# Latent-attention scores of two heads at once: 64 rows in pairs, then rotary parts in four tiles of 32 rows

**Trace summary.** How to read it: one execution, slowest core, us unless ns; L and a number is a source line. 1 busy time by engine, 2 the same in 40 slices (tenths; PEclk the granted TensorE clock), 3 DMA queues, 4 the chain that set the end, 5 groups by cost and what they waited for, 6 DMA issues and landing times.

```text
span 2200.8 us, 35090 instructions
## 1 busy us (share of the span) xinstructions
PE 2001.4 (91%) x12392; PEld 1063.3 (48%) x12392; DVE 1102.1 (50%) x2291; ACT 543.5 (25%) x1010; POOL 226.2 (10%) x311
## 2 busy tenths in 40 slices
PE   5999988999999779999699999799999996999992
PEld 3555545666666533333155555456666663333330
DVE  3545556666666442323135554666666664323224
ACT  0212123343444211111111111334444441111110
POOL 0000001111111111111000000011111111112110
PEclk9999999999999989999899999899999997999996
DMA  6011031311121479999721210332111116999986
GB/s 246 39 38 56 21 134 49 116 58 57 65 68 48 178 293 403 383 405 393 290 98 73 91 62 19 125 125 76 58 57 57 57 56 261 361 396 396 390 342 265
DMA packets 90488, 368.97 MB, mean 168 GB/s; under 512 B 14208, under 2 KB 15488, under 8 KB 71936
## 3 DMA queue, kind: packets, MB, share of 16 engines
q1 hardware_dynamic: 71936, 312.47, 37.2%
q0 software_dynamic: 13824, 33.58, 3.9%
q10 hardware_dynamic: 4608, 21.37, 2.4%
HBM read 321.23 MB, written 62.91 MB: 175 GB/s over the span
## 4 chain that ended last, share of the span: by engine, by line
PE 70%; issue 11%; DMA 8%; DVE 8%; ACT 1%; POOL 1%; SPq 0%; DVEq 0%; POOLq 0%; ACTq 0%
PE PS L712 17%; PE PS L1006 11%; PE PS L904 9%; DMA work<-h_dram,work 6%; PE PS L1022 6%; PE PS L832 5%; PE PS L854 3%; PE PS L722 3%; PE PS L835 3%; PE PS L867 2%; PE PB L845 2%; PE PA L845 1%; DVE work L1512 1%; DMA qreg<-y_dram 1%; PE PA L995 1%
## 5 line engine op out<-in xcount | busy, mean ns | idle before, releaser
L1006 PE MATMUL PS<-wreg,work 128*32 128x512 f32 x1920 | 284.5, 596 | 0.0
L1307 DVE COPY work<-PB 128x512 f32<-128x512 f32 (+1 forms) x232 | 157.2, 678 | 245.5 <-PE PB L769 103.1
L712 PE MATMUL PS<-wreg 128*128 128x512 f32 (+2 forms) x640 | 237.9, 525 | 1.8 <-ACT wreg L1098 1.8
L904 PE MATMUL PS<-wreg,work 128*128 128x512 f32 x512 | 227.5, 598 | 0.7
L1006 PE MATMUL PS<-qreg,work 128*32 128x512 f32 x1152 | 227.7, 597 | 0.0
L1512 DVE CUSTOM_DVE_ANT_0 work<-PS,wreg 128x1024 f32<-128x1024 f32 x128 | 152.5, 1220 | 94.5 <-PE PS L832 94.3
L1167 ACT ACTIVATE work<-work,mn 128x1024 f32<-128x1024 f32 x128 | 146.8, 1148 | 183.7 <-DVE mn L1512 181.8
L712 PE MATMUL PS<-wreg,work 128*128 128x512 f32 (+2 forms) x480 | 178.3, 524 | 0.0
L712 PEld LDWEIGHTS PS<-wreg 128*128 128x128 f32 x640 | 118.6, 190 | 102.7 <-issue 88.0
L1006 PEld LDWEIGHTS PS<-wreg,work 128*32 128x32 f32 x1920 | 75.4, 110 | 174.1 <-issue 169.4
L1735 DVE TENSOR_TENSOR work<-work,PS 128x256 f32<-128x256 f32 x48 | 20.2, 421 | 269.9 <-ACT work L1241 269.9
(11 more groups left out here) (213 smaller groups left out, 2777.9 us busy)
## 6 DMA issues: line engine op xcount, KB each, us to landing
wreg<-in_w_gate SPq DMA_DIRECT2D x40, 1024.0 KB, 7.8
wreg<-in_w_up SPq DMA_DIRECT2D x40, 1024.0 KB, 11.4
wreg<-in_w_down SPq DMA_DIRECT2D x40, 1024.0 KB, 12.8
qreg<-in_w_gate SPq DMA_DIRECT2D x24, 1024.0 KB, 6.5
qreg<-in_w_up SPq DMA_DIRECT2D x24, 1024.0 KB, 9.0
qreg<-in_w_down SPq DMA_DIRECT2D x24, 1024.0 KB, 13.3
out<-work SPq DMA_DIRECT2D x32, 512.0 KB, 2.7
wreg<-in_alibi SPq DMA_DIRECT2D x16, 1024.0 KB, 5.5
```

The lines of the kernel that those rows point to most:

```text
L712: t = pe.matmul(PS[:, c * HALF:c * HALF + w], hT1[odd][:, k, :], win[:, k, c0:c0 + w], start=(k == 0), stop=(k == KD - 1))
L904: t = pe.matmul(OUT[half], catT[:, k, :], wo[:, k, half * HALF:(half + 1) * HALF], start=(k == 0), stop=(k == 5))
L1006: m = pe.matmul(GU[rows, :].rearrange("p (m n) -> p m n", m=2), gT[r][:, k, rows], gate_up_of(home(expert_in(t, b), g))[:, :, k, :], start ...
L1307: t = dve.tensor_copy(dst, src)
```

**Timings so far.**

- time, median of 3: 2204.28 us
- profiled execution: its own time: 2202.58 us
- profiled execution: span: 2200.8 us
- TensorE matmuls busy: 2001.4 us, 91%
- TensorE weight loads busy: 1063.3 us, 48%
- VectorE busy: 1102.1 us, 50%
- ScalarE busy: 543.5 us, 25%
- GpSimd busy: 226.2 us, 10%
- granted TensorE clock, mean: 0.965 of full speed
- scores of the latent heads (96 rows), first to last: 354.3 us to 1809.3 us, both layers

**Task.**

```python
q_nope = _rms_norm(q[..., :64], mla_q_nope_norm_g[l])
q_rope = _rotate(_rms_norm(q[..., 64:], mla_q_rope_norm_g[l]), cos, sin)
k_nope = _rms_norm(kv[..., :64], mla_k_nope_norm_g[l])
k_rope = _rotate(_rms_norm(kr, mla_k_rope_norm_g[l]), cos, sin)   # one for all four heads
...
sc = (jnp.einsum('bqhd,bkhd->bhqk', qn, k_nope)
      + jnp.einsum('bqhr,bkr->bhqk', qr, k_rope)) * scale         # scale = 96 ** -0.5
p = jax.nn.softmax(sc, axis=-1)
return jnp.einsum('bhqk,bkhe->bqhe', p, v)
```

**Patch.** The latent heads are handled in two pairs. The queries of a tile are laid out as two blocks of 128 rows (64 dimensions without position of two heads) and two blocks of 128 rows with the rotary part of each head stored twice (32 rows each); the keys as two such pair blocks and one block with the rotary key in four copies. The scores of a pair are eight matmuls: four over 64 rows that alternate between the two heads, then four over 32 rows, each in a tile of its own with its own copy, added to the first. They are issued in the steps 2 and 4, both heads together, and none in the steps 3 and 5; VectorE and ScalarE follow the same order through `maps`. Before them `free_scores` asks for both buffers. The routing matmuls of the tile before move from behind the transposes of step 6 to ahead of them. The gains come as a small extra table that holds them for both halves of 128 rows. The diff is cut to its core; a few counts of semaphores are left out.

```diff
@@ -397,7 +397,9 @@
 
         L = Lay(qreg)
         kT = L.take(DH, SEQ)
-        kmT = L.take(MH, SEQ)
+        knT = L.take(MH // 2, SEQ)
+        krT = L.take(SEQ)
+        L.at += SEQ
         V = L.take(NT, DH * DV)
         VM = L.take(NT, MH * MV)
         win = flat(wreg, 0, (KD, D_IN))
@@ -410,11 +412,14 @@
         L.at = 7 * D
         sq = L.take(O_PU)
         mj = L.take(MH * MQ + MH * P)
-        qc, kc = L.take(MH, MQ), L.take(MH, MQ)
+        qc, kc = L.take(MH * P), L.take(3 * P)
         latT = L.take(3, P)
-        rt, rt2 = L.take(MH, ROPE), L.take(MH, ROPE)
+        rt, rt2 = (flat(qreg, 7 * SEQ + i * MH * ROPE, (MH, ROPE)) for i in range(2))
         qout = L.take(2 * HALF)
         wuq, wukv = L.take(2, MH * MQ), L.take(MH * P)
+        qcn, kcn = (a[:, 0:MH * NOPE].rearrange("p (h d) -> p h d", h=MH) for a in (qc, kc))
+        qcr = qc[:, MH * NOPE:MH * P].rearrange("p (h a r) -> p h a r", h=MH, a=2)
+        kcr = kc[:, MH * NOPE:3 * P].rearrange("p (g r) -> p g r", g=4)
         rope = L.take(4 * NT, ROPE).rearrange("p (a t) r -> p a t r", a=4)
 
         wo = flat(wreg, 6400, (KD, D))
@@ -522,7 +528,7 @@
 
         def maps(u, only=None):
 
-            both = (2 * u, 2 * u + 1) if u < DH else (u + 4,)
+            both = (2 * u, 2 * u + 1) if u < DH else (u + 4, u + 5) if u % 2 == 0 else ()
             return both if only is None else both[only:only + 1]
 
         tok = lambda i: bass.ds(i * P, P)
@@ -646,6 +652,13 @@
                 steady(sp)
                 load_expert(sp, layer, e, 3, s.o_w, s.o_w)
 
+        def load_small(sp, layer):
+            sp.dma_start(cur[:, :], small[layer]).then_inc(s.cur_loaded, 16)
+            with nc.allow_non_contiguous_dma(reason="two columns of 64 gains"):
+                for h in range(2):
+                    sp.dma_start(gqk[h * NOPE:(h + 1) * NOPE, :],
+                                 small[layer, 0:NOPE, C_MQG:C_MKG + 1]).then_inc(s.cur_loaded, 16)
+
         def load_gate_up(sp, layer, e, q, landed):
             for src, at in ((w_gate, 0), (w_up, KD * FF)):
                 sp.dma_start(slot[q][:, at:at + KD * FF].rearrange("p (k n) -> p k n", k=KD),
@@ -770,10 +783,10 @@
 
             def turn_mla():
                 pe.wait_ge(s.mla_normed, mln.next())
-                for c, bank, full, src in ((ta, PA, s.ta_full, qc), (tb, PB, s.tb_full, kc)):
+                for c, bank, full, src, parts in ((ta, PA, s.ta_full, qc, 4), (tb, PB, s.tb_full, kc, 3)):
                     pe.wait_ge(c.sem, c.next())
-                    for h in range(MH):
-                        t = pe.transpose(bank[0:MQ, h * P:(h + 1) * P], src[:, h, :], ident)
+                    for j in range(parts):
+                        t = pe.transpose(bank[:, j * P:(j + 1) * P], src[:, j * P:(j + 1) * P], ident)
                     t.then_inc(full, 1)
 
             def phase1():
@@ -827,13 +840,27 @@
                     free_scores(m + nxt, expd.k, biased.k)
                     for half in range(2):
                         ks = slice(half * HALF, (half + 1) * HALF)
-                        if u < DH:
-                            r = slice(64 * (m % 2), 64 * (m % 2) + 64)
-                            t = pe.matmul(S[m % 2][:, ks], q[r, u * P:(u + 1) * P], kT[r, u, ks],
-                                          start=True, stop=True)
-                        else:
-                            t = pe.matmul(S[m % 2][:, ks], q[0:MQ, u * P:(u + 1) * P], kmT[0:MQ, u - DH, ks],
-                                          start=True, stop=True)
+                        r = slice(64 * (m % 2), 64 * (m % 2) + 64)
+                        t = pe.matmul(S[m % 2][:, ks], q[r, u * P:(u + 1) * P], kT[r, u, ks],
+                                      start=True, stop=True)
+                    t.then_inc(s.scores_ready, 1)
+
+            def scores_mla(q, pair):
+
+                free_scores(2 * pair + 9, expd.k, biased.k)
+                at = HALF + pair * P
+                for half in range(2):
+                    ks = slice(half * HALF, (half + 1) * HALF)
+                    for h in range(2):
+                        r = slice(NOPE * h, NOPE * h + NOPE)
+                        pe.matmul(S[h][:, ks], q[r, at:at + P], knT[r, pair, ks], start=True, stop=False)
+                at += 2 * P
+                for h in range(2):
+                    for half in range(2):
+                        ks = slice(half * HALF, (half + 1) * HALF)
+                        r = slice((2 * h + half) * ROPE, (2 * h + half + 1) * ROPE)
+                        t = pe.matmul(S[h][:, ks], q[r, at:at + P], krT[r, ks], start=False, stop=True,
+                                      tile_position=((2 * h + half) * ROPE, 0))
                     t.then_inc(s.scores_ready, 1)
 
             def turn_probs(u):
@@ -909,6 +936,10 @@
                 def body(i, odd, first, last):
                     q, q_next = qs[odd], qs[1 - odd]
                     for u in range(8):
+                        if u == 6:
+                            pe.wait_ge(s.od_kept, odk.next())
+                            if not first:
+                                route_tile()
                         turn_probs(u)
                         if u == 2 and first:
                             evacuated(ta)
@@ -917,14 +948,12 @@
                             values_diff(2, True, 1)
                             evacuated(ta)
                             evacuated(tb)
-                        if u <= 5:
+                        if u < 2:
                             scores(q, u + 2)
+                        if u in (2, 4):
+                            scores_mla(q, u // 2 - 1)
                         if u == 1 and not first:
                             turn_updated(1)
-                        if u == 6:
-                            pe.wait_ge(s.od_kept, odk.next())
-                            if not first:
-                                route_tile()
                         if u == 7:
                             if not last:
                                 pe.wait_ge(s.q_loaded, ql.next())
@@ -1122,7 +1151,8 @@
 
             def keep_mla(i):
                 act.wait_ge(s.ta_full, ta.next())
-                scaled(qout[0:MQ, HALF:2 * HALF], PA[0:MQ, :], der[0:MQ, MQS:MQS + 1]).then_inc(s.ta_free, 1)
+                scaled(qout[:, HALF:HALF + 2 * P], PA[:, 0:2 * P], der[:, MQS:MQS + 1])
+                scaled(qout[:, HALF + 2 * P:2 * HALF], PA[:, 2 * P:4 * P], MQ ** -0.5).then_inc(s.ta_free, 1)
                 act.wait_ge(s.ta_free, mine.next() + 1)
                 act.dma_start(q_dram[i], qout).then_inc(s.q_stored, 16)
                 qst.next()
@@ -1416,7 +1446,7 @@
                 do(dve.tensor_tensor(rt2[:, 0, 0:16], kr[:, 16:32], rope[:, 3, i, 0:16], ALU.mult))
                 do(dve.tensor_tensor(rt2[:, 0, 16:32], kr[:, 0:16], rope[:, 3, i, 16:32], ALU.mult))
                 settle()
-                dve.tensor_tensor(kc[:, :, NOPE:MQ], over(rt[:, 0, :], MH), over(rt2[:, 0, :], MH),
+                dve.tensor_tensor(kcr, over(rt[:, 0, :], MH), over(rt2[:, 0, :], MH),
                                   ALU.add).then_inc(s.pj_normed, 1)
 
             def mla_parts():
@@ -1442,15 +1472,15 @@
             def norm_mla(i):
                 q, k = mla_parts()
                 invert_roots(12)
-                do(dve.tensor_tensor(qc[:, :, 0:NOPE], q[:, :, 0:NOPE], bc(st[:, 2, 0:4], NOPE), ALU.mult))
-                do(dve.tensor_tensor(kc[:, :, 0:NOPE], k[:, :, 0:NOPE], bc(st[:, 2, 8:12], NOPE), ALU.mult))
+                do(dve.tensor_tensor(qcn, q[:, :, 0:NOPE], bc(st[:, 2, 0:4], NOPE), ALU.mult))
+                do(dve.tensor_tensor(kcn, k[:, :, 0:NOPE], bc(st[:, 2, 8:12], NOPE), ALU.mult))
                 do(dve.tensor_tensor(q[:, :, NOPE:MQ], q[:, :, NOPE:MQ], bc(st[:, 2, 4:8], ROPE), ALU.mult))
                 settle()
                 do(dve.tensor_tensor(rt[:, :, :], q[:, :, NOPE:MQ], over(rope[:, 0, i, :], MH), ALU.mult))
                 do(dve.tensor_tensor(rt2[:, :, 0:16], q[:, :, NOPE + 16:MQ], over(rope[:, 1, i, 0:16], MH), ALU.mult))
                 do(dve.tensor_tensor(rt2[:, :, 16:32], q[:, :, NOPE:NOPE + 16], over(rope[:, 1, i, 16:32], MH), ALU.mult))
                 settle()
-                dve.tensor_tensor(qc[:, :, NOPE:MQ], rt[:, :, :], rt2[:, :, :], ALU.add).then_inc(s.mla_normed, 1)
+                dve.tensor_tensor(qcr, *(a.unsqueeze(2).broadcast_to([P, MH, 2, ROPE]) for a in (rt, rt2)), ALU.add).then_inc(s.mla_normed, 1)
 
             def keep_mla_q():
                 keep(mj[:, 0:MH * MQ], PB[:, 0:MH * MQ])
@@ -1459,7 +1489,10 @@
                 keep(mj[:, MH * MQ:], PB[:, :])
 
             def keep_mla(i):
-                keep(kmT[0:MQ, :, tok(i)], PB[0:MQ, :].rearrange("p (h t) -> p h t", h=MH), cur[0:MQ, C_MKG:C_MKG + 1])
+                dve.wait_ge(s.tb_full, tb.next())
```

(23 more changed lines are left out.)

**After the run.** The kernel now needs 6.5% more time.

The changed kernel took 2348.55 us (median of 4 runs, 2342.61 to 2349.37) against 2204.87 us before: 1.065 times the time, 95% interval 1.0628 to 1.0672, 143.7 us more. The side was forecast, the size was not: 2274 us, with a range up to 2306 us.

What follows compares the result with a forecast made beforehand. TensorE, hardly resting in the attention stage, was taken as the bound; cheaper passes against longer chains and exposed routing gave about +4.4 us a tile, +70 us over 16 tiles: 2274 us, range 2244 to 2306 us.

Steps and rivals of the forecast that it cites:

- The passes of a pair: TensorE, attention stage: a pair of latent heads takes 3.0 us instead of 3.44 us, 14 us less over 32 pairs.
- The second pair: Attention tile: two maxima and two exponentials precede the evacuation, so scores to values takes 7.3 us instead of 5.0: +2.3 us.
- The first pair: Attention tile: the same order of maxima and exponentials gives a chain of 7.3 us instead of 6.6: +0.7 us.
- The routing moved ahead of the transposes: Before the last transposes: routing no longer covers VectorE's copy and the 0.79 us scaling, exposing some +1.4 us.
- The sum of +4.4 us a tile and 70 us in all: Attention stage: the changes together cost about +4.4 us a tile, +70 us over 16 tiles.
- Nothing behind gives that back: After the last transposes: the output projection follows on TensorE, so the lost time is not recovered.
- Phase 1 about even: Phase 1: one transpose less and evacuations of the same length, so about no change.
- The rival: Attention stage: evacuations keep pace, only saved passes remain, 14 to 27 us won, about 2184 us; chance of faster 0.06.

**Why the prediction had the side right and the size wrong.**

The main cause of the measured 143.7 us is the new order of the work in the latent heads: the scores of two heads are issued together, and none are left to put between the transposes and the products behind them. It costs twice: as waits of TensorE, about 77 us, and as a lower TensorE clock that those waits bring on, about 68 us. The number that shows the split: with nothing changed but idle matmuls put into the three waits of each tile, the changed kernel took 2280.77 us instead of 2348.55 us, at a granted clock of 1.00 in all attention tiles but the first of each layer. The prediction had the first part and left the second out.

- **The passes of a pair, forecast at 3.0 us instead of 3.44 us: right.** The parts over 64 rows and over the 32 rotary rows take 1.92 and 1.07 us, 2.99 us together. The arithmetic of the change does save about 0.45 us a pair.
- **The second pair, forecast at +2.3 us a tile: right.** The chain from the start of the scores over two maxima, two exponentials and ScalarE's copy to the values took 7.29 us (7.3 us forecast) where 4.99 us passed before, with TensorE waiting 3.21 us in it. That the sum came out to 0.01 us is partly luck: VectorE's first maximum could start only 3.09 us after the scores where the sum had 2.7 us, as the passes of the two heads alternate; against that the read of the sum (0.19 us) ran beside ScalarE's other operations, the two maxima took 2.35 us and not 2.44 us, and the semaphores cost less than 0.3 us. The Trainium skill, "TensorEngine Tiling (Array Packing)", section "PSUM Bottleneck", says that packing speeds up TensorE but not the evacuation of PSUM, which can then become the bottleneck. The trace agrees so far as ScalarE's copy ends each of these waits; but VectorE and ScalarE were busy only 47% and 23% of the span, and the copy (0.58 us) came late because both maxima and both exponentials stood ahead of it.
- **The first pair, forecast at +0.7 us: right for the chain, a little low for the tile.** From the start of its scores to the products behind them 7.29 us pass instead of 6.62 us (+0.67 us). From the scores of the first pair to those of the second it is 10.14 us instead of 9.28 us (+0.86 us), and the pair starts 0.33 us later in the tile, as it asks for both score buffers, the second of which VectorE has just finished reading (a wait of 0.17 us). That 0.33 us was not in the sum.
- **The routing moved ahead of the transposes, forecast at +1.4 us: right.** At full clock 6.06 us pass from the start of the second pair's products with the values to the last transposes instead of 4.54 us, +1.5 us.
- **The sum of +4.4 us a tile and 70 us in all: right for the waits, and wrong as the total.** With the clock held up the tile took 5.05 us more and the kernel 77 us more. The step that failed is that the kernel was summed at the clock it had before. Attention tiles ran at a granted clock of 1.00 because TensorE hardly rested; with the waits of 1.38, 3.21 and 1.28 us those shown ran at 0.97 and 0.87 in turn, and took 58.8 and 64.1 us. The clock fell from 2.4 to 1.2 GHz during the 3.21 us wait and, in every other of these tiles, stayed there for some 15 us, through matmuls that had been at full rate. The Trainium skill, "TensorE: Matmul & The Clock Gate", Part 1, says that the throttled state is the default and that activity is what releases it, and its table has two states, 1.2 and 2.4 GHz. The trace agrees: where a stretch isn't a mixture, its granted clock is 1.00 or 0.50. The trace of the kernel before had the price of such a wait in its first attention tile, behind a wait of 4.17 us: 16 passes that take 2.05 us elsewhere took 3.36 us.

```profile
349.46 1.09 PE L776 MATMUL PA<-cst,work 128*96 128x128 f32 x4 [4.17 <-DVE work L1307]
...
351.19 3.36 PE L854 MATMUL PS<-qreg,work 128*128 128x128 f32 x16
```

- **"Nothing behind gives that back": right**, and more was lost there, as the slow clock reached into the next tile's scores.
- **Phase 1 about even: right.** The first scores of the attention stage start at 321.4 us instead of 319.8 us.
- **The rival, that the evacuations keep pace and 14 to 27 us are won: wrong.** Its upper end had no working behind it: the cheapest pair of the prediction, 1.9 + 0.9 = 2.8 us, gives 20 us. With the evacuations put back between the two heads and the routing back in its place, the kernel took 2247.35 us, still 2% slower than before: TensorE waited 2.08 us for the transposes of the second head (step 5 of a tile), where the scores of the last head used to stand.

That the row tiles (the matmuls over 64 and 32 rows) are not the main cause is shown from the other side too. The kernel before with the new order and its old 96-row matmuls took 2293.52 us, 90 us more than before, without any row tile of the change. The other 55 us come with the row tiles. Part of them is the alternating of the heads, which makes both ready late: VectorE's first maximum starts 3.09 us after the scores, where it starts at 1.92 us with the 96-row matmuls one head after the other, and the longest wait is 3.21 us instead of 2.23 us. The rest is clock, and how far the row tiles themselves have a part in that stays open.

What each wait is worth in clock can't be added up. Filling only the 3.21 us wait gave 49.5 us; taking only the 1.28 us wait away, by putting the routing back behind the transposes, gave 66.9 us, of which some 25 us are the order; and filling all three gave 67.8 us. In the first of these the clock fell at the 1.28 us wait that was left; in the second it fell in fewer tiles and for a shorter time, though the 3.21 us wait was in all of them. Nor do the lengths of the waits settle it: with row tiles and waits of 0.75, 2.08 and 1.28 us the clock was 0.93 and 0.90 in the attention stages of the two layers, with the 96-row matmuls and waits of 0.80, 2.23 and 1.28 us it was 0.96 and 0.94. How the chip weighs several waits against one another, no run shows.

**What to carry to other kernels.**

When two pieces of work are issued together to pack an engine, look at what the second one used to cover: here each head's scores stood between a transpose and the products behind it, and a saving of 0.9 us of passes a tile cost 5.9 us of cover. Look also at when the first result is ready, and not only at when the last one is: the packed passes of a pair were 0.45 us shorter, but the two heads finished together, and the first maximum started 1.2 us later after the scores than with one head after the other. The row tiles with one head after the other were not tried. A new wait on a TensorE that runs at full clock can cost more than its length, as it did here; price it by the rows behind the nearest such wait, and where a stretch was at a granted clock of 1.00 say what keeps it there. Idle matmuls in the waits are a quick test of how much of a loss is clock: here they gave back 68 us and left the dependences alone.

**What the runs showed of the hardware that was not expected.**

- The clock fell to 1.2 GHz at a wait of 1.28 us (with the longest wait filled), with waits of 0.62 and 1.38 us in the 16 us before it and TensorE busy in between: the granted clock was 0.98 from 549.0 to 551.8 us and 0.50 from there to 555.0 us.
- Nearly the same waits had different prices in successive tiles (58.8 and 64.1 us in turn): the clock came back after 3 us in one and after some 15 us in the next.
- Float32 matmuls over 64 rows and 512 columns went through at nearly twice the rate of those over 96 rows: eight passes in 1.92 us against four in 1.72 us. A single pass is no shorter (median 0.589 us against 0.592 us); two run at a time. It made no difference whether the two halves of the rows alternate (the new pairs) or come one after the other (the differential maps): 1.99 us for the eight passes in both. Eight passes of 32 rows took 1.07 us, each 0.640 us by the median.
